# A loop over steps for TensorE's expert rows, and eight picks found and fetched on their own

**Profiler page.** The page is one execution under the profiler, slowest core; times in us unless marked ns, Lnnn a source line. Parts: engine busy times, 40 slices in busy tenths (PEclk is TensorE's granted clock), DMA queues, the critical chain, the costliest instruction groups (busy, mean ns, idle before and its releaser), DMA issues.

```text
span 3876.1 us, 41778 instructions
## 1 busy us (share of the span) xinstructions
PE 3197.7 (82%) x15104; PEld 2320.4 (60%) x15104; DVE 2512.3 (65%) x4584; ACT 1236.1 (32%) x1913; POOL 1038.0 (27%) x1133
## 2 busy tenths in 40 slices
PE   8999999999999999999999875655567985555456
PEld 7897888968887688888886652222224672222122
DVE  6655676666765667664664566767664566676675
ACT  5445444444442445444443221111111212111110
POOL 2000000000000000000000166666663046666666
PEclk9999999999999999999999987777778997777778
DMA  6634555535554456562563489999998288999998
GB/s 215 208 124 147 196 192 186 186 115 182 182 195 150 141 165 200 169 219 85 180 218 131 164 316 366 374 372 370 371 369 300 72 325 339 370 369 373 378 361 335
DMA packets 413641, 940.79 MB, mean 243 GB/s; under 512 B 24688, under 2 KB 209552, under 8 KB 413472
## 3 DMA queue, kind: packets, MB, share of 16 engines
q0 software_dynamic: 150800, 547.19, 37.2%
q1 hardware_dynamic: 260784, 389.57, 29.7%
q10 hardware_dynamic: 1888, 1.84, 0.1%
HBM read 937.45 MB, written 1.05 MB: 242 GB/s over the span
## 4 chain that ended last, share of the span: by engine, by line
PE 59%; DVE 21%; another core or an unknown queue 8%; issue 8%; POOL 3%; DMA 1%; ACT 1%; DVEq 0%; POOLq 0%; ACTq 0%; SPq 0%
PE pair L1007 16%; PE pair L1013 8%; DVE wide_ring L2593 6%; PE pair L776 5%; PE pair L777 5%; PE pair L778 5%; PE pair L849 4%; PE pair L870 4%; DVE pair L2633 3%; DVE arena L2593 2%; PE pair L1401 2%; POOL wide_ring L2778 2%; PE pair L857 2%; DVE deep_ring L2593 1%
## 5 line engine op out<-in xcount | busy, mean ns | idle before, releaser
L1441 PE MATMUL pair<-wide_ring,arena 128*128 128x512 f32 x912 | 472.0, 664 | 366.4 <-issue 232.4
L1842 DVE TENSOR_TENSOR wide_lo<-wide_ring,wide_hi 128x2048 fp32r<-128x2048 f32 x212 | 486.0, 2293 | 393.4 <-ACT wide_hi L1536 392.2
L2753 POOL TENSOR_TENSOR small<-small,minus_half 128x1 f32<-128x1 f32 (+2 forms) x31 | 25.1, 811 | 2302.3 <-DVE small L1999 1606.3
L1007 PE MATMUL pair<-x_both,wide_hi 128*128 128x512 f32 x2688 | 639.8, 390 | 0.0
L1441 PEld LDWEIGHTS pair<-wide_ring,arena 128*128 128x128 f32 x912 | 187.0, 212 | 637.7 <-issue 519.4
L1007 PEld LDWEIGHTS pair<-x_both,wide_hi 128*128 128x128 f32 x2688 | 498.5, 188 | 99.5
L1536 ACT ACTIVATE wide_hi<-wide_ring 128x2048 fp32r<-128x2048 f32 x212 | 404.4, 1912 | 456.2 <-DMA wide_ring<-in_ffn_w_gate_up 304.8
L2593 DVE CUSTOM_DVE_ANT_0 wide_ring<-wide_ring,pair 128x1024 f32<-128x1024 f32 x306 | 369.2, 1213 | 34.0 <-issue 25.1
L1013 PEld LDWEIGHTS pair<-x_both,wide_lo 128*128 128x128 f32 x2688 | 344.6, 191 | 13.1
L1013 PE MATMUL pair<-x_both,wide_lo 128*128 128x256 f32 x2688 | 348.7, 283 | 0.0
L2778 POOL DMA_INDIRECT wide_ring<-in_peer_v,pk_idx x318 | 307.4, 967 | 148.4 <-issue 93.2
(11 more groups left out here) (372 smaller groups left out, 5528.4 us busy)
## 6 DMA issues: line engine op xcount, KB each, us to landing
wide_ring<-in_ffn_w_gate_up SPq DMA_DIRECT2D x174, 1024.0 KB, 9.6
deep_ring<-in_ffn_w_down SPq DMA_DIRECT2D x88, 1024.0 KB, 5.0
wide_ring<-in_sb_w_qkv SPq DMA_DIRECT2D x12, 2048.0 KB, 12.6
wide_ring<-in_w_in SPq DMA_DIRECT2D x12, 2048.0 KB, 9.9
wide_ring<-in_moba_w_qkv SPq DMA_DIRECT2D x6, 2048.0 KB, 12.1
wide_ring<-in_peer_w_q SPq DMA_DIRECT2D x6, 2048.0 KB, 10.0
deep_ring<-in_sb_w_o SPq DMA_DIRECT2D x8, 1024.0 KB, 7.6
deep_ring<-in_w_out SPq DMA_DIRECT2D x8, 1024.0 KB, 7.5
```

The lines of the kernel that those rows point to most:

```text
L1007: mm(work[2 * j + u][:, 0:2 * TOK], wide_hi[:, split_at(ph, j), k, u], x_both[:, k].rearrange("p a t -> p (a t)"), start=k == 0, stop=Fals ...
L1441: ins = mm(acc[t][h][:, :], pk_diag[:, s % 2, k], row_at(ph, row)[:, h * 512:(h + 1) * 512], start=first, stop=last, skip_group_check=True)
L1842: V.tensor_tensor(wide_lo[:, split_at(ph, j)], half_panel(ph, wide_ring[:, slot], j), wide_hi[:, split_at(ph, j)].bitcast(F32), ALU.subtra ...
```

**Old kernel.**

| what | value |
|---|---|
| time, median of 3 runs | 3737.55 us (3736.75 to 3740.91) |
| span of the profiled execution (the page gives no other time for it) | 3876.1 us |
| busy in the span: TensorE / VectorE / ScalarE / GpSimd | 3197.7 / 2512.3 / 1236.1 / 1038.0 us |
| gathered by the software queue | 547.19 MB |
| TensorE idle before its v rows for "issue", 2200 to 2950 us | 232.6 us |
| first gathers of the two layers | at 2208.3 us and about 3122 us |

**Computes.**

```python
def peer(xn, w_q, keys1, keys2, u, v):
    q = (xt @ w_q).reshape(T, PEER_HEADS, 2, PEER_HALF)
    s1 = jnp.einsum('thd,nd->thn', q[:, :, 0], keys1).astype(jnp.float32)
    s2 = jnp.einsum('thd,nd->thn', q[:, :, 1], keys2).astype(jnp.float32)
    v1, i1 = lax.top_k(s1, PEER_TOPK)
    v2, i2 = lax.top_k(s2, PEER_TOPK)
    cand = (v1[..., :, None] + v2[..., None, :]).reshape(T, PEER_HEADS, PEER_TOPK * PEER_TOPK)
    sc, ci = lax.top_k(cand, PEER_TOPK)
...
    experts = (e1 * PEER_NKEYS + e2).reshape(T, hk)
    gates = jax.nn.softmax(sc, axis=-1).reshape(T, hk).astype(xn.dtype)
...
        ub = jnp.take(u, eb, axis=0)
        hb = jax.nn.gelu(jnp.einsum('tkd,td->tk', ub, xb), approximate=False)
        vb = jnp.take(v, eb, axis=0)
        return jnp.einsum('tk,tkd->td', gb * hb, vb)
```

**Patch.** TensorE's loop over the steps becomes a hardware loop: for each tile, a body of two steps (24 rows) runs several times, and the steps that are left stand behind it. For that, a row of v has a place that depends only on its number in the step (16 places), and the u rows take turns in the 10 others, after an opening in which 18 u rows use all places that are free by then. The accumulators are set by a product with zeros, since a loop body can't start them. The first eight picks of a layer's step 0 are found by a short chain of their own, `pick_eight`, over eight instead of sixteen candidates a side; GpSimd fetches their u rows right after it, and the other eight once the normal chain of step 0 is done. The addition of the second token tile now stands between `pick_eight` and that chain.

```diff
@@ -71,6 +71,8 @@
 BURST = 16
 STEPS = TT * PK_HEADS
 PICK_STAGES = 15
+EIGHT = 8
+EIGHT_STAGES = 11
 
 
 ON_VECTOR = 4
@@ -120,13 +122,27 @@
 
 
 ROWS_USED, ROWS_MIXED, ROW_AFTER = count_rows()
+LOOP_STEPS = 2
+LOOP_ROWS = sum(len(on_tensor(step)) for step in range(LOOP_STEPS))
+LOOPED = (PK_HEADS, PK_HEADS - LOOP_STEPS)
 ROW_NUMBER = {row: k for k, row in enumerate(ROWS)}
 
 
 
-OPENING = [*range(18), *range(8), *range(18, 22), *range(8, 14), *range(22, 26)]
-ROUND = [*range(14, 18), *range(8), *range(18, 22), *range(8, 14), *range(22, 26)]
-SLOT_OF = [(OPENING + ROUND * len(ROWS))[k] for k in range(len(ROWS))]
+U_PLACES = [*range(4, 8), *range(4), 8, 9]
+V_PLACES = [*range(18, 22), *range(10, 18), *range(22, 26)]
+OPENING = 18
+
+
+def place_of(table, step, n):
+
+    if table == "v":
+        return V_PLACES[n]
+    k = step * BURST + n
+    return [*U_PLACES, *range(10, 18)][k] if k < OPENING else U_PLACES[(k - OPENING) % len(U_PLACES)]
+
+
+SLOT_OF = [place_of(*row) for row in ROWS]
 USES = [[k for k in range(len(ROWS)) if SLOT_OF[k] == slot] for slot in range(ROWSLOTS)]
 
 
@@ -461,6 +477,7 @@
             "row_mixed",
             "rows_folded",
             "pick_stage",
+            "pick_eight",
             "gate_exp",
             "gelu",
             "rden",
@@ -1425,23 +1442,32 @@
                     key_scores(ph, u - 1)
                 key_scores(ph, UNITS - 1)
 
-                made = 0
-                for s in range(STEPS):
-                    t = s // PK_HEADS
-                    if s == PK_HEADS:
-                        pe.wait_ge(S["row_used"], ROWS_USED * i + ROW_AFTER["u", s - 1, BURST - 1][1])
+                def mix_rows(s, r=None, last=False):
+
                     for k, n in enumerate(on_tensor(s)):
-                        made += 1
-                        pe.wait_ge(S["diag_made"], ROWS_MIXED * i + made)
+                        made = ROWS_MIXED * i + ROW_AFTER["v", s, n][1]
+                        pe.wait_ge(S["diag_made"], made if r is None else r * LOOP_ROWS + made)
                         row = ROW_NUMBER["v", s, n]
-                        await_row(pe, ph, row)
-                        first = s % PK_HEADS == 0 and k == 0
-                        last = s % PK_HEADS == PK_HEADS - 1 and k == len(on_tensor(s)) - 1
+                        slot, loads = row_loads(i, row)
+                        pe.wait_ge(row_in[slot], 16 * loads if r is None else r * (16 * LOOP_STEPS) + 16 * loads)
                         for h in range(2):
-                            ins = mm(acc[t][h][:, :], pk_diag[:, s % 2, k],
-                                     row_at(ph, row)[:, h * 512:(h + 1) * 512], start=first, stop=last,
-                                     skip_group_check=True)
+                            ins = mm(acc[s // PK_HEADS][h][:, :], pk_diag[:, s % 2, k],
+                                     row_at(ph, row)[:, h * 512:(h + 1) * 512], start=False,
+                                     stop=last and k == len(on_tensor(s)) - 1, skip_group_check=True)
                         ins.then_inc(S["row_mixed"], 1)
+
+                for t, looped in enumerate(LOOPED):
+                    s0 = t * PK_HEADS
+                    if t > 0:
+                        pe.wait_ge(S["row_used"], ROWS_USED * i + ROW_AFTER["u", s0 - 1, BURST - 1][1])
+                    for h in range(2):
+                        mm(acc[t][h][:, :], zeros_tok[:, 0:P], xT[:, 0:2].rearrange("p c t -> p (c t)"),
+                           start=True, stop=False, skip_group_check=True)
+                    with pe.Fori(0, looped // LOOP_STEPS) as r:
+                        for s in range(s0, s0 + LOOP_STEPS):
+                            mix_rows(s, r)
+                    for s in range(s0 + looped, s0 + PK_HEADS):
+                        mix_rows(s, None, s == s0 + PK_HEADS - 1)
 
             pe.wait_ge(S["identity"], 1)
             for ph in phases:
@@ -2514,13 +2540,72 @@
                 V.tensor_copy(xT[:, 4:8, 0:P], peer_turn_bank(1)[:, :].rearrange("p (a b) -> p a b", a=4)
                               ).then_inc(S["moved_odd"], 1)
 
+            def pick_eight(ph):
+
+
+                i = ph.i
+                top, cands = slice(0, EIGHT), pk_cands[:, 0:EIGHT * EIGHT]
+                hot = pk_hot.rearrange("p a b -> p (a b)")[:, 0:2 * EIGHT * EIGHT]
+                sums = pk_e[:].rearrange("p m s -> p (m s)")[:, 0:2 * EIGHT]
+                stage = EIGHT_STAGES * i
+
+                def made(ins):
+                    ins.then_inc(S["pick_eight"], 1)
+
+                def await_made(n):
+                    dve.wait_ge(S["pick_eight"], stage + n)
+
+                dve.wait_ge(S["key_scores_read"], UNITS * i + unit_of(0, 0) + 1)
+                V.max(pk_v[:, 0, top], pk_S[:, 0, 0, 0])
+                made(V.max(pk_v[:, 1, top], pk_S[:, 0, 0, 1]))
+                await_made(1)
+                V.max_index(pk_i[:, 0, top], pk_v[:, 0, top], pk_S[:, 0, 0, 0])
+                made(V.max_index(pk_i[:, 1, top], pk_v[:, 1, top], pk_S[:, 0, 0, 1]))
+                await_made(2)
+                V.tensor_copy(pk_if[:, 0, top], pk_i[:, 0, top])
+                V.tensor_scalar(pk_if[:, 1, top], pk_i[:, 1, top], float(i * EXPERTS), None, ALU.add)
+                shape = [P, EIGHT, EIGHT]
+                made(V.tensor_tensor(cands.rearrange("p (a b) -> p a b", a=EIGHT),
+                                     pk_v[:, 0, top].unsqueeze(2).to_broadcast(shape),
+                                     pk_v[:, 1, top].unsqueeze(1).to_broadcast(shape), ALU.add))
+                await_made(3)
+                dve.wait_ge(S["gate_exp"], STEPS * i)
+                made(V.max(pk_sc[:, 0, top], cands))
+                await_made(4)
+                made(V.max_index(pk_ci[:, top], pk_sc[:, 0, top], cands))
+                await_made(5)
+                V.tensor_scalar(pk_abu[:, 0, top], pk_ci[:, top], 3, None, ALU.logical_shift_right)
+                made(V.tensor_scalar(pk_abu[:, 1, top], pk_ci[:, top], EIGHT - 1, None, ALU.bitwise_and))
+                await_made(6)
+                V.tensor_copy(pk_ab[:, 0, top], pk_abu[:, 0, top])
+                made(V.tensor_copy(pk_ab[:, 1, top], pk_abu[:, 1, top]))
+                await_made(7)
+                shape = [P, EIGHT, EIGHT]
+                for m in range(2):
+                    part = hot[:, m * EIGHT * EIGHT:(m + 1) * EIGHT * EIGHT].rearrange("p (s j) -> p s j", s=EIGHT)
+                    ins = V.tensor_tensor(part, pk_ab[:, m, top].unsqueeze(2).to_broadcast(shape),
+                                          iota16[:, top].unsqueeze(1).to_broadcast(shape), ALU.is_equal)
+                made(ins)
+                await_made(8)
+                for m in range(2):
+                    part = hot[:, m * EIGHT * EIGHT:(m + 1) * EIGHT * EIGHT].rearrange("p (s j) -> p s j", s=EIGHT)
+                    ins = V.tensor_tensor(part, part, pk_if[:, m, top].unsqueeze(1).to_broadcast(shape), ALU.mult)
+                made(ins)
+                await_made(9)
+                made(V.tensor_reduce(sums, hot.rearrange("p (r j) -> p r j", j=EIGHT), AX, ALU.add))
+                await_made(10)
+                made(V.scalar_tensor_tensor(out=pk_idx[:, 0, top], in0=sums[:, 0:EIGHT], scalar=float(NKEYS),
+                                            in1=sums[:, EIGHT:], op0=ALU.mult, op1=ALU.add))
+
             def pick_stage(ph, s, n):
 
 
                 i, t, h, b = ph.i, s // PK_HEADS, s % PK_HEADS, s % 2
                 S2 = [pk_S[:, h, t, m] for m in range(2)]
                 cands = pk_cands
-                if n == 0:
+                if s == 0 and n == 0:
+                    dve.wait_ge(S["pick_eight"], EIGHT_STAGES * (i + 1))
+                elif n == 0:
                     dve.wait_ge(S["key_scores_read"], UNITS * i + unit_of(h, t) + 1)
                 else:
                     dve.wait_ge(S["pick_stage"], PICK_STAGES * (STEPS * i + s) + n)
@@ -2528,7 +2613,7 @@
                     for m in range(2):
                         ins = V.max(pk_v[:, m, 0:8], S2[m])
                 elif n == 1:
-                    for m in range(2):
+                    for m in range(2 if s else 0):
                         V.max_index(pk_i[:, m, 0:8], pk_v[:, m, 0:8], S2[m])
                     for m in range(2):
                         ins = V.match_replace(S2[m], pk_v[:, m, 0:8], S2[m], -3e38)
@@ -2573,8 +2658,9 @@
                 elif n == 13:
                     ins = V.tensor_reduce(pk_e[:].rearrange("p m s -> p (m s)"), pk_hot, AX, ALU.add)
                 else:
-                    ins = V.scalar_tensor_tensor(out=pk_idx[:, s], in0=pk_e[:, 0], scalar=float(NKEYS),
-                                                 in1=pk_e[:, 1], op0=ALU.mult, op1=ALU.add)
+                    new = slice(EIGHT if s == 0 else 0, TOPK)
+                    ins = V.scalar_tensor_tensor(out=pk_idx[:, s, new], in0=pk_e[:, 0, new], scalar=float(NKEYS),
```

(10 more changed lines are left out.)

**Estimate beforehand.** Row transfers, 98% busy at 375 GB/s in mid-stage, were taken to bound the kernel. Terms of 4 + 2 - 1.5 = 4.5 us a layer, 9 us for both, gave 3728.5 us; range 3708 to 3749.

**Outcome.** The edit cost 0.58% of the run time.

The changed kernel takes 3758.39 us (median of 4 runs, 3757.23 to 3759.43) against 3737.78 us of the kernel before (3736.75 to 3740.91): 20.6 us more, ratio 1.0058, 95% interval 1.0046 to 1.0070. The forecast was 3728.5 us, faster, with 3749 us as the upper end.

A forecast was written before the change was run, and what follows sets the result against it.

The forecast's parts named there:

- transfers bound the stage: Middle of the expert stage: row gathers keep transfer engines 98% busy at 375 GB/s, TensorE works less than half the time.
- the first row comes 5 us earlier and 4 of them are passed on: Before the first gather: picking eight takes 3.7 instead of 8.8 us; queries end sooner, gaining some 4 us a layer.
- eight rows fewer ahead cost up to 11 us a layer, of which most comes back: Stop at the first coefficients: u's ten places cost up to 11 us; queries ending sooner leave net 1.5 us a layer.
- strongest way to the other side: Head of the stage: queries don't end sooner, eight rows are lost in full, 11 - 4 us a layer, 3752 us.
- the three stretches without transfers: Per layer: 5 us almost empty before the first gather, 7.67 us before the fifteenth row, 9.71 us before the first coefficients.
- looping TensorE's code gives 2 us a layer: TensorE's rows: less code relieves 232.6 us of "issue" idling in one layer, mostly off the path; 2 us a layer allowed.

**Why the prediction was wrong.**

**The main cause of the loss.** In each expert layer the change stops the transfer of rows at the head of the stage, because u rows have ten places of their own instead of taking turns through all 26. A layer fetches 512 rows in a fixed order, and a row that finds its place still taken holds up all that follow. VectorE frees u's places by its dots, and before it goes on with the dots of the second step it waits for the coefficients of the first. These come 77.0 us into the stage in both kernels. By then the kernel before has issued 48 rows and the changed one 40: the next would be a u row, whose place holds a row with its dot still to come. Over the first 100 us of the first layer's stage the transfers run at 322 GB/s instead of 360; the missing 38 GB/s x 100 us are 9.3 us of transfer time at the 409 GB/s of the steady part. The stages are 10.3 and 8.9 us longer. The new places alone, without loop and picks, made the kernel slower by 0.46% (0.29 to 0.63%), and a single added wait that stops the old kernel at the same row made it slower by 0.48% (0.31 to 0.65%); the whole change made it slower by 0.58% (0.46 to 0.70%). Another 2.4 us, once per program, come from GpSimd's last DRAIN instruction, 9.00 instead of 6.55 us in every trace with the new places; why is open. Together that is 21.6 us, where the medians differ by 20.6.

What the loop adds is small, though it was never run alone. It doesn't touch the head: the 41st and the 61st row are issued 79.2 and 104.3 us into the stage with everything changed and with the places alone. From the issue of the 61st row on, the stage takes 592.2 and 591.5 us (first and second layer) with everything changed, 590.7 and 591.3 us in the kernel before, 591.9 and 591.0 us with the eight picks alone, 590.9 and 590.2 us with the places alone. So the loop costs at most some 1.5 us a layer, and it gains nothing that shows.

**That transfers bound the stage: right.** In the middle of the stage rows stream at 409 GB/s before and after. So a stop at the head is not made up later, and this is why a wait of some us in 690 shows in the total at all.

**That the first row comes 5 us earlier and 4 of them are passed on: half right.** The short chain takes 4.0 us (3.7 were estimated) and the first row comes 4.8 us earlier. But nothing is passed on. The point at which rows stop is tied to the first coefficients, not to the first row, so an earlier start only makes the stop longer: with the eight picks alone it grew from 2.69 to 5.63 us, and the time was 3737.21 us against 3735.16. With the new places the 41st row comes 79.18 us into the stage with the eight picks and without them.

**That eight rows fewer ahead cost up to 11 us a layer, of which most comes back: this is the step that failed.** The cost was found and sized about rightly and then discounted to 1.5 us, on the ground that the queries would end sooner while transfers are idle. They didn't: TensorE works through the queries without a pause from 2218 to about 2268 us of the kernel before, its last query product ends 71.5 us into the stage in both kernels, and the coefficients behind it stayed at 77.0 us. The term of 1.5 us measured 8.9 and 7.6 us in the two layers with the new places alone, and the stages of the whole change are longer by 9.6 us on average. The prediction's strongest way to the other side, with the eight rows lost in full, gave 3752 us; its mechanism was the right one. With no gain from the earlier start it would have come to 3759.5 us (3737.5 + 2 x 11). That this is so close to the measured 3758.39 is partly luck: the stages lost less than 11 us each, and the 2.4 us at the program's end were in no term.

**Where the discount came from.** It rested on gaps in the queries (TensorE idle 10.5 us for "issue" before its query products of one layer) and on a wait of 7.67 us for one of them, both from a profile whose span was 138 us above the timed runs: its two expert stages took 758 and 759 us, against 686 and 687 in the second profile of the same kernel. There TensorE's query products have no wait for "issue", the fifteenth row waits 0.30 us, the first coefficients come 77.0 us into the stage instead of 95.8, and rows stream at 409 instead of 375 GB/s. Of the three stretches without transfers that the prediction counted on, the second was absent from an undisturbed execution and the third shrank from 9.71 to 2.69 us. What disturbed the first profile no run shows.

**That looping TensorE's code gives 2 us a layer: not found.** This rested on 232.6 us of idle time for "issue" before TensorE's v rows in one layer. In the second profile these products wait for "issue" in neither layer; their largest group sat idle 245.8 us in both layers together, 229.8 of them for rows to arrive. There was nothing for the loop to relieve. On this point the Trainium skill ("Runtime: NRT & Kernel Launch", section "Instruction fetch mechanics") says that engines stream their code by DMA in blocks and that a taken branch to code outside the current window costs a fetch. Here the instruction queue moved 1.62 MB before and 1.49 MB after, and behind the 61st row the loop cost at most some 1.5 us; no run shows a stall at the branch by itself.

**What to carry to other kernels.**

Where a stage is bound by transfers, ask for every place in a ring which event frees it, and count how many transfers are out when the slowest of these events comes. Splitting a shared ring into fixed parts can leave the steady state untouched and still lose at the head, and an earlier start gains nothing while a fixed later point holds the stream. Then ask what holds that point. Here it was the order of ScalarE's instructions: the dots for the first coefficients were done 54.5 us into the stage, and their gelu stood behind the copies for all queries until 76.6. Moving it ahead was not tried. Before reading waits from a profile, compare its span with the timed runs: if it is some per cent longer, its stalls may not be the kernel's.

**What the runs showed of the hardware.**

Rows of 128 x 4 KB, gathered by index, stream at 409 GB/s (2300 to 2850 us, before and after) with one issue on GpSimd every 1.25 us or so, of which 0.94 us is the instruction. The Trainium skill ("DMA: Bandwidth & Descriptors", section "Specifications") gives 435 GB/s as the ceiling of the fabric and about 358 GB/s as the share of the memory for each core; the measured 409 GB/s lies between them, above the second, with one core running.

The time behind the head lay within 2.1 us (590.2 to 592.3) in 14 layers of seven kernels, with unrolled or looped code, old or new places, two orders at the head. In this stage the loss at the head could be read, to about 2 us, from the issue time of a single row.
